# Rotary rotation of q and k: a TensorE matrix product replaced by two half-height VectorE multiplications

**Profiler page.** How to read it: one execution, slowest core, us unless ns; L and a number is a source line. 1 busy time by engine, 2 the same in 40 slices (tenths; PEclk the granted TensorE clock), 3 DMA queues, 4 the chain that set the end, 5 groups by cost and what they waited for, 6 DMA issues and landing times.

```text
span 3455.6 us, 55350 instructions
## 1 busy us (share of the span) xinstructions
PE 3409.5 (99%) x20824; PEld 3023.2 (87%) x20824; DVE 2685.6 (78%) x3854; ACT 1877.0 (54%) x2825; POOL 1739.7 (50%) x1505
## 2 busy tenths in 40 slices
PE   8999999999999999999999999999999999999999
PEld 7888888899999988887888888888888888888888
DVE  8769887668888866788888658877688888668875
ACT  6555786455555554775544434444766544444443
POOL 4325772258888822154666306653154666206640
PEclk9999999999999999999999999999999999999999
DMA  5544556655555556544555665566544555665566
GB/s 189 171 165 156 169 182 183 188 191 180 190 180 178 192 173 190 190 141 143 186 190 190 187 195 190 189 186 192 184 147 147 188 190 190 187 191 191 192 186 181
DMA packets 177050, 624.53 MB, mean 181 GB/s; under 512 B 19784, under 2 KB 25616, under 8 KB 175760
## 3 DMA queue, kind: packets, MB, share of 16 engines
q1 hardware_dynamic: 171216, 606.11, 54.3%
q10 hardware_dynamic: 5568, 14.89, 1.2%
HBM read 618.75 MB, written 2.17 MB: 180 GB/s over the span
## 4 chain that ended last, share of the span: by engine, by line
PE 89%; DVE 3%; POOL 3%; ACT 3%; issue 2%; DMA 0%; ACTq 0%; SPq 0%; POOLq 0%; DVEq 0%
PE psG L541 48%; PE psG L542 24%; PE psG L536 5%; PE psG L538 4%; PE psG L537 4%; ACT WH L784 1%; DVE WL L1272 1%; PE psM L682 1%; POOL GV L1947 1%; ACT L804 1%; POOL SQ L1778 0%; PE psM L521 0%; PE psM L565 0%; POOL g_t L1901 0%; PE psM L556 0%
## 5 line engine op out<-in xcount | busy, mean ns | idle before, releaser
L1272 DVE TENSOR_TENSOR WL<-RAW,WH 128x1024 fp32r<-128x1024 f32 (+1 forms) x1162 | 1512.1, 1301 | 509.3 <-ACT WH L784 506.9
L784 ACT ACTIVATE WH<-RAW 128x1024 fp32r<-128x1024 f32 (+1 forms) x1162 | 1215.1, 1046 | 982.0 <-PE psG L542 755.8
L541 PE MATMUL psG<-H,WH 128*128 128x512 f32 x4736 | 1687.7, 401 | 16.2 <-DVE H L1279 12.7
L542 PE MATMUL psG<-H,WL 128*128 128x256 f32 x4736 | 1319.3, 279 | 0.0
L541 PEld LDWEIGHTS psG<-H,WH 128*128 128x128 f32 x4736 | 892.0, 188 | 220.4 <-issue 12.7
L541 PE MATMUL psG<-Y,WH 128*128 128x512 f32 x2944 | 1031.1, 396 | 0.0
L542 PEld LDWEIGHTS psG<-H,WL 128*128 128x128 f32 x4736 | 894.5, 189 | 2.8
L542 PE MATMUL psG<-Y,WL 128*128 128x256 f32 x2944 | 819.5, 278 | 0.0
L541 PEld LDWEIGHTS psG<-Y,WH 128*128 128x128 f32 x2944 | 552.4, 188 | 131.1 <-issue 0.7
L542 PEld LDWEIGHTS psG<-Y,WL 128*128 128x128 f32 x2944 | 553.9, 188 | 0.2
L1956 POOL TENSOR_SCALAR fou<-fsu,PAR 128x256 f32<-128x256 f32 x88 | 179.4, 2039 | 550.7 <-DVE fsu L1319 550.7
(11 more groups left out here) (358 smaller groups left out, 3565.8 us busy)
## 6 DMA issues: line engine op xcount, KB each, us to landing
RAW<-in_w_up SPq DMA_DIRECT2D x352, 512.0 KB, 3.6
RAW<-in_w_o_in SPq DMA_DIRECT2D x162, 512.0 KB, 3.6
RAW<-in_w_e_in SPq DMA_DIRECT2D x128, 512.0 KB, 3.5
RAW<-in_w_down SPq DMA_DIRECT2D x128, 512.0 KB, 3.6
RAW<-in_w_in SPq DMA_DIRECT2D x112, 512.0 KB, 3.5
RAW<-in_w_o SPq DMA_DIRECT2D x72, 512.0 KB, 3.3
RAW<-in_w_e_out SPq DMA_DIRECT2D x64, 512.0 KB, 3.9
RAW<-in_w_o_out SPq DMA_DIRECT2D x64, 512.0 KB, 3.8
```

The source lines that it names most:

```text
L541: e.matmul(o, wh, x, start=k == 0, stop=False, skip_group_check=True)
L542: ins = e.matmul(o[:, 0:T], wl, x[:, 0:T], start=False, stop=last, skip_group_check=True)
L784: copy = lambda o, i, scale=1.0: e.activation(o, i, ACT.Copy, scale=scale)
L1272: tt(WL_[c % NRAW][:, 0:n], RAW_[c % NRAW][:, 0:n], WH_[c % NW][:, 0:n].bitcast(F32), SUB).then_inc(sem("wl"), 1)
```

**Timings so far.**

| | before |
|---|---|
| runs, us | 3450.05, 3458.86, 3453.9 |
| median, us | 3453.9 |
| profiled execution: own time, span, us | 3457.43, 3455.6 |
| granted TensorE clock, mean | 0.997 |
| busy: PE, PEld, DVE, ACT, POOL | 99%, 87%, 78%, 54%, 50% |
| chain that ended last | PE 89%, DVE 3%, POOL 3%, ACT 3%, issue 2% |

**Task.**

```python
def apply_rope(x, cos, sin):
    x1, x2 = jnp.split(x, 2, axis=-1)
    return jnp.concatenate([x1 * cos - x2 * sin, x2 * cos + x1 * sin], axis=-1)

for l in range(2):
    h = rms_norm(x, norm1_g[l])
    q, k, v, gu, gv = jnp.split(h @ w_in[l], splits, axis=-1)
    q = apply_rope(rms_norm(q.reshape(B, S, 8, 128), q_norm_g[l]), cos, sin)
    k = apply_rope(rms_norm(k.reshape(B, S, 2, 128), k_norm_g[l]), cos, sin)
    attn = banded_window_attention(q, k, v, sink[l])
    sgu = chunked_spatial_gating(gelu(gu), gelu(gv), ...)
    x = x + concatenate([rms_norm(attn), rms_norm(sgu)]) @ w_o[l]
    x = x + conv_gated_ffn(rms_norm(x), w_up[l], ..., w_down[l])
```

**Modification.** The rotation matmul and its PSUM tile are gone. VectorE multiplies partitions 64 to 127 of the normed head by the sine rows there and writes partitions 0 to 63 of `qq`, and the other half the other way round; both operands are in SBUF, and the sine table's second half now has the sign. The multiplication by the cosine on GpSimd waits for that product and no longer for TensorE. The square's column sum, its root and the norm come one beat later, the transposition of the probabilities and the copy of it one later, the product with v, its copy and its square two later, and the final norm of attention two later. On ScalarE the two copies now stand first in each beat's attention work.

```diff
-        S.event("attn", l, S.end_of("Q", l * 8 + 7) + 32)
+        S.event("attn", l, S.end_of("Q", l * 8 + 7) + 34)
...
-    CC = slots("CC", 1, 8, 4 * T + P)[0]
-    COS, SIN, ROT = CC[:, 0:T], CC[:, T:2 * T], CC[:, 2 * T:2 * T + P]
+    CC = slots("CC", 1, 8, 4 * T)[0]
+    COS, SIN = CC[:, 0:T], CC[:, T:2 * T]
...
# TensorE
-                for i in at(kind, b - 4):
+                for i in at(kind, b - 5):
                     a = qk_n(kind, i)
                     w.wait_ge(sem("q_sq"), a + 1)
                     colsum(("qc", a), qq[a % 4])
-            for kind in ("K", "Q"):
-                for i in at(kind, b - 10):
-                    a = qk_n(kind, i)
-                    use = take(("qr", a))
-                    w.wait_ge(sem("q_n"), a + 1)
-                    w.wait_ge(sem("cc"), 16 * (a // 10 + 1))
-                    ready(use, e.matmul(use.ap[:, 0:T], ROT, qs[a % 4], start=True, stop=True))
...
-            for i in at("Q", b - 25):
+            for i in at("Q", b - 26):
                 use = take(("pt", i))
...
-            for i in at("Q", b - 29):
+            for i in at("Q", b - 31):
                 use = take(("pv", i))
...
# ScalarE
         def attention(b):
+            for i in at("Q", b - 27):
+                use = small[("pt", i)]
+                w.wait_ge(sem("small"), use.done)
+                if i >= 2:
+                    w.wait_ge(sem("small"), small[("pv", i - 2)].done)
+                copy(apt[i % 2 * 2], use.ap[:, 0:T])
+                copy(apt[i % 2 * 2 + 1], use.ap[:, T:2 * T]).then_inc(use.sem, 1)
+            for i in at("Q", b - 32):
+                use = small[("pv", i)]
+                w.wait_ge(sem("small"), use.done)
+                copy(AT[i % 8], use.ap[:, 0:T]).then_inc(use.sem, 1)
...
-                for i in at(kind, b - 5):
+                for i in at(kind, b - 6):
                     a = qk_n(kind, i)
                     root(small[("qc", a)], qq[a % 4], 1.0 / P, sem("q_rms"))
...
-            for i in at("Q", b - 26):
-                use = small[("pt", i)]
-                (the same copies as above)
-            for i in at("Q", b - 30):
-                use = small[("pv", i)]
-                (the same copy as above)
...
# VectorE
-                for i in at(kind, b - 7):
+                for i in at(kind, b - 8):
                     a = qk_n(kind, i)
                     (the norm's multiplication, then_inc q_n)
             for kind in ("K", "Q"):
                 for i in at(kind, b - 11):
                     a = qk_n(kind, i)
-                    use = small[("qr", a)]
-                    w.wait_ge(sem("small"), use.done)
+                    o, x = qq[a % 4], qs[a % 4]
+                    w.wait_ge(sem("q_n"), a + 1)
                     w.wait_ge(sem("cc"), 16 * (a // 10 + 1))
-                    tt(qq[a % 4], use.ap[:, 0:T], SIN, MUL).then_inc(use.sem, 1)
+                    tt(o[0:64, :], x[64:128, :], SIN[64:128, :], MUL)
+                    tt(o[64:128, :], x[0:64, :], SIN[0:64, :], MUL).then_inc(sem("q_sin"), 1)
             for kind in ("K", "Q"):
                 for i in at(kind, b - 14):
                     a = qk_n(kind, i)
-                    w.wait_ge(small[("qr", a)].sem, small[("qr", a)].out)
+                    w.wait_ge(sem("q_sin"), a + 1)
...
# GpSimd
                 for i in at(kind, b - 12):
                     a = qk_n(kind, i)
-                    w.wait_ge(sem("small"), small[("qr", a)].done)
+                    w.wait_ge(sem("q_sin"), a + 1)
                     w.wait_ge(sem("cc"), 16 * (a // 10 + 1))
                     tt(qs[a % 4], qs[a % 4], COS, MUL).then_inc(sem("q_cos"), 1)
...
-            for i in at("Q", b - 31):
+            for i in at("Q", b - 33):
                 (the attention output's square)
...
# tables
-    R["c_att"] = np.concatenate([..., np.concatenate([sin, sin], 0), rot, *masks], 1)
+    R["c_att"] = np.concatenate([..., np.concatenate([sin, -sin], 0), *masks], 1)
```

More of the change, by code:

```diff
@@ L405, in build @@
     BS = slots("BS", 1, 4, 1024)[0]
-    CC = slots("CC", 1, 8, 4 * T + P)[0]
-    COS, SIN, ROT = CC[:, 0:T], CC[:, T:2 * T], CC[:, 2 * T:2 * T + P]
-    MSK = [CC[:, 2 * T + P + i * T:2 * T + P + (i + 1) * T] for i in range(2)]
+    CC = slots("CC", 1, 8, 4 * T)[0]
+    COS, SIN = CC[:, 0:T], CC[:, T:2 * T]
+    MSK = [CC[:, 2 * T + i * T:2 * T + (i + 1) * T] for i in range(2)]
     qs = slots("qs", 4, 13)
@@ L1169, in attention @@
                 ins.then_inc(sem("a_exp"), 1)
-            for i in at("Q", b - 26):
-                use = small[("pt", i)]
-                w.wait_ge(sem("small"), use.done)
[L1173 to L1176, removed]
-            for i in at("Q", b - 30):
-                use = small[("pv", i)]
-                w.wait_ge(sem("small"), use.done)
-                copy(AT[i % 8], use.ap[:, 0:T]).then_inc(use.sem, 1)
             for l in at("attn", b - 4):
@@ L2109, in arrays @@
     cos, sin = np.cos(ang).T, np.sin(ang).T
-    rot = np.zeros((P, P))
-    rot[i[:64] + 64, i[:64]] = -1.0
-    rot[i[:64], i[:64] + 64] = 1.0
     t = np.arange(T)
     masks = [np.where(np.abs(t[None, :] - (b * P + i)[:, None]) <= 128, 0.0, -1e30) for b in range(2)]
-    R["c_att"] = np.concatenate([np.concatenate([cos, cos], 0), np.concatenate([sin, sin], 0), rot, *masks], 1)
+    R["c_att"] = np.concatenate([np.concatenate([cos, cos], 0), np.concatenate([sin, -sin], 0), *masks], 1)
     return {k: f(v.astype(np.float32) if k.startswith("c_") else v) for k, v in R.items()}
```

**After the run.** New time over old: 0.9975, so close to no change.

| | before | after |
|---|---|---|
| median of 8 runs, us | 3453.80 | 3445.66 |
| lowest to highest, us | 3450.05 to 3458.86 | 3442.49 to 3450.27 |
| ratio, 95% interval | | 0.9975, [0.9966, 0.9984] |
| profiled execution: own time, span, us | 3457.43, 3455.6 | 3444.83, 3443.0 |
| granted TensorE clock, mean | 0.997 | 0.998 |

The changed kernel is 8.1 us faster, a quarter of a per cent. From the page of the kernel after: busy us, share and instructions of PE, PEld, DVE, ACT, POOL, then the chain that ended last by engine.

What follows compares the result with a forecast made beforehand. The prediction took TensorE to set the pace in the attention stages. From 3453.9 us it took 8.6 for the matmuls, added 1 for collisions and took off 1 for column sums: about 3445 us, between 3437 and 3454.

Steps and rivals of the forecast that it cites:

- The price of a matmul: TensorE's stream in the attention stages: one rotation costs 0.43 us, so removing 20 saves 8.6 us, all on the path.
- The size of VectorE's new work: VectorE, per head: two SBUF half products less the one PSUM product, 0.44 us a head, 8.8 us in all.
- Most of it should stay off the path: VectorE in the attention stages: about 4.4 us of new work a layer fits about 7 us free in 60.
- collisions: Attention stages: steps a beat or two later have no TensorE wait worth a microsecond; 1 us added back as allowance.
- the later column sums: TensorE's column sums of the squares: a beat later they find their squares ready; 1 us taken off.
- The way to the slow side: Output projection waits for the later attention norm, 5.6 us, and VectorE's added 8.8 us is exposed: about 3460 us.

**Why the number was right, and the step that was not.**

**Main cause.** Time is saved because 20 float32 matmuls of 0.43 us, 8.6 us in all, leave a stream on TensorE that has almost no free time, and because in the full change, and only there, TensorE does not wait the time away again. The kernel went from 3453.80 to 3445.66 us. With the rotation moved to VectorE and all other steps left on their beats it took 3459.6 us, 5.7 us more than the kernel before; with the beats moved and the rotation left on TensorE, 3453.6 us, no change. Neither part gains anything alone; the rotation's move brings 7.9 us once the beats are later, close to the 8.6 us of the matmuls.

**The price of a matmul was right.** It was read from the spacing of TensorE's matmuls, 0.78 us with a rotation between them and 0.35 without. Issuing each rotation four times lengthened the same spacing to 2.07 us, again 0.43 each. The kernel's time then grew by 21.3 us and not by 60 x 0.43 = 25.8. In the one profiled execution TensorE's idle time was 2.3 us lower and the loss to a lower clock 3.6 us lower, but over all executions the clock was that of the kernel before (0.998); where the missing 4.5 us went stays open.

**The size of VectorE's new work was too small.** The prediction took durations, two of 0.426 us less one of 0.412, 0.44 us a head and 8.8 us in all. VectorE's busy time grew by 11.3 us, 0.56 a head. The starts show why. The old product began and the next operation followed 0.33 us later, overlapping its 0.42 us. The two half products begin 0.43 us apart and the next operation 0.45 us after the second: 0.88 us where there were 0.33, without overlap. That the operands lie in SBUF isn't the reason, for in the changed kernel the full-height addition of two SBUF tiles is followed by the next operation after 0.34 us:

```profile
1468.81 0.42 DVE L1624 TENSOR_TENSOR qs<-qs,qq 128x256 f32<-128x256 f32 x1
1469.15 1.22 DVE L1265 TENSOR_TENSOR WL<-RAW,WH 128x1024 fp32r<-128x1024 f32 x1
```

The Trainium skill, page "VectorE: DVE Perf Modes", section "Two Vector instructions with no wait between them", gives a model for this: an instruction starts only when all earlier ones have finished if an input starts in another group of 32 partitions than the first input of the last instruction that read that memory, or its output in another than the last output written there. The first half reads from partition 64 on and writes from 0, the second the other way round, and what follows writes from 0 again; the trace agrees by the starts just named. It agrees at the first half too: with the rotation alone it starts 0.51 us after a norm of 0.48 us, where the old product started after 0.40.

**The step that failed: "Most of it should stay off the path".** The prediction compared 4.4 us of new VectorE work a layer with 7 us free in 60, gave 1 us to collisions, and took 1 us off for the later column sums. Free time in a window does not say where it lies. With the rotation alone TensorE's idle time in the two layers rose from 17.3 to 26.5 us, and the loss to a lower granted clock from 7.0 to 12.6 us: 14.8 us given back where 8.6 were saved. When the two products of every head were computed twice in the changed kernel, it took 14.2 us more for 16.8 us of added products. So VectorE's work reaches the path. In the changed kernel it cost TensorE little (idle time 18.1 us against 17.3) only because the later beats made room for it: they brought 3459.6 - 3445.7 = 13.9 us there, and not 1. Nor is the gain the one that was named: the steps that were made later had waits in the kernel before, none longer than 0.8 us, but 2.6 us together for the squares and 1.3 us for the probabilities. The later beats alone removed both and gained nothing. In their trace other waits are longer instead, 3.8 us, before none, for the tile that a head's column sum held, and 4.6 us, before 0.4, for the gate's values, and TensorE's idle time is 17.6 us against 17.3.

**How it reaches TensorE.** The engines run in program order. In the kernel with the rotation alone, the longer rotation delays the scores that follow it on VectorE (norm to scores 1.39 us, before 0.73); ScalarE waits for their maximum (2.58 us, before 1.92), then runs two exponentials and the next weight split, and only then the square of a new head. TensorE stands at that head's column sum with all weight blocks behind it: 2.37 us at one place, before 0.78. Counted from the column sum of the head before, the square comes 0.70 us later, and TensorE is there 0.89 us earlier, as two rotation matmuls of 0.43 us are gone from its way. So over half of that wait's growth is the saved time stood away again, and 0.70 us is new loss, to which the fall of the clock adds about 1.8 us.

**What the later beats do.** The column sum one beat later lets the square arrive: its waits fell from 9.2 to 2.0 us. Alone this gained nothing (3461.2 us, 5.6 over the kernel before, which was measured beside it), because the root is later as well and still held the PSUM tile that the second score of another head takes next, 11.6 us of waits with 1.28 us of table load in each. For such a load the Trainium skill, page "ScalarE activation tables: per-element evaluation and per-set limits", section "What a function is on this engine", gives 1283 ns; the trace agrees. The later transposition and product alone took away the waits for the probabilities and left 8.2 us of waits for the square (3456.7 us, 1.1 over the kernel before, which was measured beside it). With both, the order of use becomes column sum (beat 5), score, score, transposition (6), product (7): the tile of the column sum goes to the product, a beat after its root, and the waits for that tile are 2.7 us in all, those for the squares 1.8 us. TensorE's idle time is then 18.1 us, as before the change, and the matmuls' time is kept. That order follows from the beats of the program; the releasers in the traces agree with it. What share ScalarE's new order of copies has in this was not tried apart.

**The way to the slow side** that the prediction named for the whole change had all of VectorE's new work exposed and the output projection waiting for attention's later norm, 3460 us. The first half of it was real, but only without the later beats (3459.6 us; that the figures meet is chance). The second half was not: no wait of the output projection for attention's norm shows in any trace. The range held by luck. Two terms were put at 1 us each, one against the other: what VectorE's work costs, which is 5.7 + 8.6 = 14.3 us when the beats stay, and what the later beats bring back, which is 13.9 us. They nearly cancel. So the number was right, and the reason why VectorE's work would cost nothing was not.

**What to carry to other kernels.**

When work leaves a full engine for one that is busy four fifths of the time, price it by the spacing of starts on both engines, and then follow each in-order chain from the new work back to the full engine; free time in the window is no answer. Move the steps that would wait together with the work, and check which shared buffer each later step now holds and for whom: a beat more for one step can be a wait for another. A change in two parts is judged by running each part alone, since here both alone gain nothing and together 8 us.

**What the runs showed of the hardware.**

- An operation on 64 partitions takes VectorE as long as one on 128 of the same free length, 420 against 426 ns; two of them that change halves don't overlap (starts 0.43 and 0.45 us apart, against 0.33 after a full-height one of 412 ns with a PSUM operand and 0.34 after one of 426 ns with both operands in SBUF).
- A wait of 2.4 us on TensorE could cost about 1.8 us more: after it the low-part matmuls started 0.64 us apart instead of 0.35, and the window's granted clock was 0.91 instead of 1.00. Over the two layers the clock's loss was 12.6 us in one execution of that kernel and 7.0 in one of the kernel before, and the clock's mean over all their executions was 0.996 and 0.998. In the Trainium skill the page "TensorE: Matmul & The Clock Gate", section "Part 1: The HAM clock gate (the "warmup" mystery)", has the array at half rate by default and released by activity; the starts 0.64 us apart after the wait here agree.
